# One ring of 1 MiB weight slots, expert sets written out, gate and up as two passes

### What does this kernel compute?

```python
D_MODEL, SEQ, DEPTH = 1024, 256, 2
N_GROUPS, EXPERTS_PER_GROUP, EXPERT_FF = 4, 8, 256

def hierarchical_moe(hs, ...):
    # top-1 group, then top-2 experts in it; combine: (tokens, 32 experts)
    hg = einsum('sd,edf->sef', hs, w_gate)
    hu = einsum('sd,edf->sef', hs, w_up)
    act = silu(hg) * hu * combine[..., None]
    return einsum('sef,efd->sd', act, w_down)

for l in range(DEPTH):
    proj = rms_norm(x, norm1_g[l]) @ w_in[l]              # 1024 x 3072
    o_da, o_sb = diff_attention(...), stick_breaking_attention(...)
    x = x + concatenate([o_da, o_sb], -1) @ w_out[l]      # 1024 x 1024
    x = x + hierarchical_moe(rms_norm(x, norm2_g[l]), ...)
```

### Which lines change?

All weights go through one buffer of 19 slots of 1 MiB. The input blocks are loaded as two halves of 1 MiB each. Expert weights follow one list per layer: gate of four lanes, up of four lanes, down of four lanes, set after set, each into the slot of the part 19 places ahead of it, as soon as `gu_used` (gate and up of that set) or `dn_used` (its down) says so. The loops over sets are written out in the program of each engine. Gate and up are two passes of 256 columns each, into two banks, and VectorE waits for the up pass only at the last of its four steps. In a set with a second round, that round's tokens are gathered before the first gate/up, and its gate and up follow behind those of the first round. The last set no longer gathers a following one. The core of the diff (load side, TensorE's passes, order within a set):

```diff
+SLOT = 2048
+PLAIN = 13
+SLOT_STAGE, SLOT_VALUES, SLOT_SCRATCH = 13, 14, 15
+SLOTS_W = 19
+PARTS = 3 * LANES
+GATE, UP, DOWN = range(3)
+
+GIVEN = [3, 4, 5, 6, 7, "stage", 8, 9, 10, 11, "values", "s16", "s17", "s18", "s15", 12, 13, 14, 15]
+SHARED = {"stage": SLOT_STAGE, "values": SLOT_VALUES, "s15": 15, "s16": 16, "s17": 17, "s18": 18}
...
-        wbuf = sb("wbuf", [P, (SLOTS_W + 1) * SLOT + SLOT // 2])
-        dnbuf = sb("dnbuf", [P, LANES, FC * D])
+        wbuf = sb("wbuf", [P, SLOTS_W * SLOT])
...
+            def wait_part_used(l, n):
+                used = dn_used if n % PARTS // LANES == DOWN else gu_used
+                sp_.wait_ge(used, l * SETS + n // PARTS + 1)
+
...
+                for half in range(2):
+                    m = 2 * i + half
+                    if m >= PLAIN:
+                        sp_.wait_ge(proj_ps, l * 12 + tile_number((m - PLAIN) // 2, TT - 1))
+                    elif l > 0:
+                        wait_part_used(l - 1, last_part_in(m))
+                    at = block_slots(l, i)[half]
+                    sp_.dma_start(slot(at).rearrange("p (k c) -> p k c", c=HALF),
...
-            def load_rest(l, g, parity):
-                sp_.wait_ge(slot_used, g * LANES + (l * UNITS + BLOCKS))
-                load_gate(l, g, parity, 3)
...
-                    load_gu(l, g + 1, 1 - parity, 0)
...
-                    sp_.wait_ge(dn_used, g + l * SETS)
-                    for j in range(LANES):
-                        load_dn(l, g, j)
-                    load_gu(l, g + 1, 1 - parity, 1)
-                    load_gu(l, g + 1, 1 - parity, 2)
-                    load_up(l, g + 1, 1 - parity, 3)
...
+            def load_part(l, n):
+                g, kind, j = n // PARTS, n % PARTS // LANES, n % LANES
+                if n < SLOTS_W:
+                    wait_given(l, n)
                 else:
...
+                    wait_part_used(l, n - SLOTS_W)
+                at = expert_slot(l, n)
+                sp_.dma_start(slot(at), (w_gate_e, w_up_e, w_down_e)[kind][l * EXPERTS + g * LANES + j])\
+                   .then_inc(slot_in[at], 16)
...
+            def expert_pass(bank, half, src, l, g, kind):
+                for k in range(KC):
+                    for j in range(LANES):
+                        w = slot(expert_slot(l, part(g, kind, j))).rearrange("p (k f) -> p k f", k=KC)
+                        last = MM(ps[bank][j * SLOTS:(j + 1) * SLOTS, half], src[:, k, j * SLOTS:(j + 1) * SLOTS],
+                                  w[:, k, :], start=(k == 0), stop=(k == KC - 1))
+                return last
+
+            def wait_parts(l, g, kind):
+                for j in range(LANES):
+                    n = part(g, kind, j)
+                    wait_slot(pe, l, "expert", n, 0, expert_slot(l, n))
+
+            def gate_up(s, n, half, src, l, g):
                 pe.wait_ge(s["hg_d"], n)
                 pe.wait_ge(s["hg_a"], n)
-                for k in range(KC):
-                    for j in range(LANES):
-                        gate, up = 2 * lane_slot(l, parity, j), up_at(l, parity, j) * 2 // SLOT
-                        MM(ps[2][j * SLOTS:(j + 1) * SLOTS, :].rearrange("p (a f) -> p a f", a=2),
-                           src[:, k, j * SLOTS:(j + 1) * SLOTS], halves[:, gate:up + 1:up - gate, k, :],
-                           start=(k == 0), stop=(k == KC - 1))
-                pe.drain().then_inc(s["gu_ps"], 1)
-
-            def transpose_act(s, n):
+                wait_parts(l, g, GATE)
+                expert_pass(GATE_BANK, half, src, l, g, GATE)
+                pe.drain().then_inc(s["gate_ps"], 1)
+                wait_parts(l, g, UP)
+                expert_pass(UP_BANK, half, src, l, g, UP)
+                pe.drain().then_inc(s["up_ps"], 1)
...
-            def expert_set(l, g, parity, last):
-                for j in range(LANES):
-                    pe.wait_ge(gu_in[parity][j], g * 16 + (l * SETS + 2 - parity) * 16)
-                gate_up(first, g + (l * GATHERS + 1), hgT, l, parity)
-                most = pe.value_load(cnt[0:1, bass.ds(g, 1)], min_val=0, max_val=SEQ)
-                n = pe.snap(g + l * SETS + 1)
-                with pe.If(most <= SLOTS):
-                    pe.sem_inc(slot_used, LANES)
-                following = pe.snap(g + l * GATHERS + 2)
-                gather(first, following)
-
-                pe.wait_ge(x_moe, g + (l * SETS + 1))
-                pe.wait_ge(x_more, g * MORE + (l * SETS * MORE + 1))
-                pe.wait_ge(first["selwT_out"], g + (l * GATHERS + 1))
-                transpose_weights(first, following, 6)
-                transpose_act(first, n)
-
-                def early(m):
-                    pe.wait_ge(first["hg_d"], g + (l * GATHERS + 2))
-                    pe.wait_ge(first["hg_a"], g + (l * GATHERS + 2))
-                    gather(more, m, sel_more)
-                    transpose_weights(more, m, 7, selw_more)
-                    gate_up(more, m, hgT_more, l, parity)
-                    pe.wait_ge(more["selwT_out"], m)
-                    with pe.If(most <= 2 * SLOTS):
-                        pe.sem_inc(slot_used, LANES)
+            def expert_set(l, g, most):
+                n = l * SETS + g + 1
+                m = (n - 1) * MORE + 1
 
                 def late(m):
-                    pe.wait_ge(more["actT_out"], m)
-                    pe.wait_ge(x_moe0, n)
-                    down(more, l, last)
-                    with pe.If(most <= 2 * SLOTS):
-                        pe.sem_inc(dn_used, 1)
-                    pe.wait_ge(x_moe, g + (l * SETS + 2))
+                    pe.wait_ge(x_moe, n + 1)
+                    transpose_act(more, m, more_half)
+                    down(more, m, l, g)
                     scatter(more, m, selwT_more)
 
...
+                with pe.If(most > SLOTS):
+                    pe.wait_ge(first["hg_d"], n)
+                    pe.wait_ge(first["hg_a"], n)
+                    pe.wait_ge(x_moe, n)
+                    pe.wait_ge(x_more, m)
+                    gather(more, m, sel_more)
+                    transpose_weights(more, m, more_half, selw_more)
+                gate_up(first, n, first_half, hgT, l, g)
+                with pe.If(most > SLOTS):
+                    pe.wait_ge(first["act_out"], n)
+                    gate_up(more, m, more_half, hgT_more, l, g)
                     pe.wait_ge(more["selwT_out"], m)
-                    scatter(more, m, selwT_more)
-
-                second_round_early(pe, g + l * SETS, most, early)
-                for j in range(LANES):
-                    if last:
-                        pe.wait_ge(dn_last_in[j], (l + 1) * 16)
-                    else:
-                        pe.wait_ge(dn_in[j], g * 16 + (l * (SETS - 1) + 1) * 16)
-                pe.wait_ge(first["actT_out"], n)
-                down(first, l, last)
+                with pe.If(most <= 2 * SLOTS):
+                    pe.sem_inc(gu_used, 1)
+                if g + 1 < SETS:
+                    gather(first, n + 1)
+                    pe.wait_ge(x_moe, n)
+                    pe.wait_ge(x_more, m)
+                    pe.wait_ge(first["selwT_out"], n)
+                    transpose_weights(first, n + 1, first_half)
+                else:
+                    pe.wait_ge(x_moe, n)
+                    pe.wait_ge(x_more, m)
+                transpose_act(first, n, first_half)
+                down(first, n, l, g)
                 with pe.If(most <= SLOTS):
                     pe.sem_inc(dn_used, 1)
+                if g + 1 < SETS:
+                    pe.wait_ge(first["selwT_out"], n + 1)
+                scatter(first, n, selwT2[g % 2])
+                further_rounds(pe, m, most, late, whole, PE_MORE)
                 with pe.If(most > SLOTS):
-                    transpose_act(more, pe.snap(g * MORE + (l * SETS * MORE + 1)))
-                pe.wait_ge(first["selwT_out"], g + (l * GATHERS + 2))
-                scatter(first, n, selwT2[parity])
-                further_rounds(pe, g + l * SETS, most, late, whole, PE_MORE)
-                with pe.If(most > 2 * SLOTS):
-                    pe.sem_inc(slot_used, LANES)
+                    with pe.If(most > 2 * SLOTS):
+                        pe.sem_inc(gu_used, 1)
                     pe.sem_inc(dn_used, 1)
 
...
-                gather(first, l * GATHERS + 1)
-                transpose_weights(first, l * GATHERS + 1, 6)
+                gather(first, l * SETS + 1)
+                transpose_weights(first, l * SETS + 1, first_half)
                 pe.wait_ge(routed, l + 1)
-
-
-                with pe.Fori(0, SETS // 2 - 1) as pair:
-                    expert_set(l, pe.snap(pair * 2), 0, False)
-                    expert_set(l, pe.snap(pair * 2 + 1), 1, False)
-                with pe.Fori(SETS // 2 - 1, SETS // 2) as pair:
-                    expert_set(l, pe.snap(pair * 2), 0, False)
-                    expert_set(l, pe.snap(pair * 2 + 1), 1, True)
+                for g in range(SETS):
```

(159 more changed lines are left out.)

131 lines of the change are left out of this document (45 added, 86 removed).

### What does the profiler show before the change?

The page is one execution under the profiler, slowest core; times in us unless marked ns, Lnnn a source line. Parts: engine busy times, 40 slices in busy tenths (PEclk is TensorE's granted clock), DMA queues, the critical chain, the costliest instruction groups (busy, mean ns, idle before and its releaser), DMA issues.

```text
span 841.8 us, 10581 instructions
## 1 busy us (share of the span) xinstructions
PE 687.6 (82%) x3752; PEld 345.9 (41%) x3753; DVE 311.0 (37%) x692; ACT 124.0 (15%) x302; POOL 9.0 (1%) x19
## 2 busy tenths in 40 slices
PE   7998999887667688688799989997874874787885
PEld 4445465553332333242344545647331331333423
DVE  0337622443322424333324463425332332334333
ACT  3115521100000000000031343211000000000100
POOL 0000000010000000000010000000000000000000
PEclk8999999989979989999999999998987997999999
DMA  8795036829999999987397221492599999999531
GB/s 288 249 388 201 0 140 268 341 16 373 420 418 415 420 422 420 420 345 297 111 347 280 106 95 33 178 425 114 195 421 418 362 420 419 392 422 420 230 163 52
DMA packets 49809, 240.81 MB, mean 286 GB/s; under 512 B 7425, under 2 KB 7713, under 8 KB 25153
## 3 DMA queue, kind: packets, MB, share of 16 engines
q1 hardware_dynamic: 49120, 238.61, 70.9%
q0 software_dynamic: 608, 0.99, 1.0%
HBM read 238.54 MB, written 1.05 MB: 285 GB/s over the span
## 4 chain that ended last, share of the span: by engine, by line
PE 64%; issue 16%; DMA 5%; DVE 4%; PEldq 4%; ACT 2%; PEld 2%; DVEq 1%; ACTq 1%; SPq 0%
PE bank L1014 18%; PE bank L1159 16%; PE bank L1140 8%; PE bank L1112 7%; PE bank L1185 6%; DMA wbuf<-in_w_gate 4%; PEldq L1178 4%; PE bank L1071 1%; PE bank L1058 1%; DMA wbuf<-in_w_in 1%; ACT qkT L533 1%; PEld bank L1176 1%; PE bank L1176 1%; PE bank L1091 1%; PE bank L1084 1%
## 5 line engine op out<-in xcount | busy, mean ns | idle before, releaser
L1159 PE MATMUL bank<-wbuf,qkT 128*32 128x512 f32 x1024 | 135.1, 681 | 72.7 <-issue 65.9
L1014 PE MATMUL bank<-wbuf,hTbuf 128*128 128x512 f32 x384 | 170.8, 601 | 1.6 <-DMA wbuf<-in_w_in 1.1
L1014 PEld LDWEIGHTS bank<-wbuf,hTbuf 128*128 128x128 f32 x384 | 72.9, 193 | 90.5 <-issue 88.9
L1159 PEld LDWEIGHTS bank<-wbuf,qkT 128*32 128x32 f32 x1024 | 40.3, 123 | 165.0 <-issue 163.4
L1140 PE MATMUL bank<-qkT,xn 128*128 128x128 f32 x576 | 71.3, 284 | 20.2 <-issue 20.2
L1140 PEld LDWEIGHTS bank<-qkT,xn 128*128 128x128 f32 x576 | 68.4, 198 | 34.6 <-issue 34.6
L787 DVE TENSOR_TENSOR x_sb<-x_sb,bank 128x512 f32<-128x512 f32 x72 | 46.3, 684 | 77.1 <-PE bank L1185 77.1
L1176 PE MATMUL bank<-dnbuf,qkT 128*32 128x512 f32 x512 | 61.6, 597 | 10.9 <-DVE qkT L776 7.3
L764 DVE TENSOR_SCALAR qkT<-qkT 128x256 f32<-128x256 f32 x18 | 5.3, 294 | 145.6 <-ACT qkT L529 145.6
L1112 PE MATMUL bank<-wbuf,hTbuf 128*128 128x512 f32 x128 | 56.0, 593 | 0.0
L529 ACT ACTIVATE qkT<-bank 128x256 f32<-128x256 f32 x18 | 6.9, 385 | 276.7 <-PEq L1162 276.7
(11 more groups left out here) (187 smaller groups left out, 584.5 us busy)
## 6 DMA issues: line engine op xcount, KB each, us to landing
wbuf<-in_w_gate SPq DMA_DIRECT2D x64, 1024.0 KB, 13.4
wbuf<-in_w_up SPq DMA_DIRECT2D x64, 1024.0 KB, 18.2
dnbuf<-in_w_down SPq DMA_DIRECT2D x56, 1024.0 KB, 12.1
wbuf<-in_w_in SPq DMA_DIRECT2D x10, 2048.0 KB, 19.3
wbuf<-in_w_out SPq DMA_DIRECT2D x4, 2048.0 KB, 18.4
wbuf<-in_w_down SPq DMA_DIRECT2D x8, 1024.0 KB, 12.1
wbuf<-in_w_in SPq DMA_DIRECT2D x4, 1024.0 KB, 9.1
x_sb<-in_x SPq DMA_DIRECT2D x2, 512.0 KB, 4.9
```

The lines of the kernel that those rows point to most:

```text
L1014: last = MM(ps[PROJ_BANK[i][t]][:, :], hT[:, k, t * P:(t + 1) * P], w[:, k, :], start=(k == 0), stop=(k == KC - 1))
L1159: MM(ps[2][j * SLOTS:(j + 1) * SLOTS, :].rearrange("p (a f) -> p a f", a=2), src[:, k, j * SLOTS:(j + 1) * SLOTS], halves[:, gate:up + 1:u ...
```

### How fast was the old version?

| what | before |
|---|---|
| time, median of 3 (lowest to highest) | 853.59 us (851.2 to 855.09) |
| the profiled execution, its time / its span | 843.71 / 841.8 us |
| TensorE busy | 687.6 us, 82% |
| VectorE / ScalarE busy | 311.0 / 124.0 us |
| loads of gate, up, down | 64 of 1 MiB each |
| HBM read | 238.54 MB, 285 GB/s over the span |
| slices of 40: highest / the level of most in the experts | 425 / about 420 GB/s |
| experts of layer 0 / layer 1, first to last gate/up and scatter | about 179 to 420 / 589 to 835 us |

### What was expected?

The prediction took weight transfers to bound the expert stretch and a serial TensorE chain the tail. Gains of 28 + 20 = 48 us, less 12 for passes and 10 for code, net about 26: 853.6 becomes 828 us, range 806 to 858.

### What happened to the run time?

The kernel now needs 5.9% more time.

The changed kernel takes 901.09 us (median of 10 runs, 897.65 to 906.99) where the kernel before takes 852.33 us beside it: a ratio of 1.0588, 95% interval 1.055 to 1.0625. It is 5.9% slower; 828 us was forecast.

A forecast was written before the change was run, and what follows sets the result against it.

The forecast's parts named there:

- the expert stretch was bound by the weights: Expert stretch, layer 1: TensorE busy 122.87 of 177 us, transfers running at 93% and 382 GB/s.
- TensorE had about 24 us of work to a set: Expert sets: TensorE needs about 24 us for one, its weights 30 us at 420 GB/s.
- its term for code and branches: Whole kernel: written-out code with its more numerous branches put at 10 us of cost.
- 48 less 12: Whole kernel: gross gain 28 + 20 = 48 us; two gate/up passes cost 12 us in all.
- forecast up to 16: Layer 1 expert stretch: 67.6 MB at 420 GB/s is 161 of 177 us, so up to 16 us can go.
- forecast 10: Tail behind the last weights, about 74 us long: 10 us less per layer.
- half-width passes would not stay at 108 ns a record: Gate/up passes: half-width records expected at about 70 ns each, against 110 ns for full 512-column records.
- the 70 ns expected: Half-width gate/up records: about 70 ns each, making a round 9 us against 7.07 us.
- not 2: Gate/up split in two passes: 2 us more in each of three rounds per tail, 12 us in all.
- dear passes: Gate/up rival: pairs stay at 108 ns, tail rounds cost 42 us, about 864 us; slower overall had chance 0.22.

The follow-up runs named there:

- one or the other: Changed kernel, TensorE's program only: without third and later rounds, 862.8 us; or without the second round's early code in all sets but set 6, 860.93 us.

### Why was the prediction wrong?

**The main cause.** The changed kernel is slower because TensorE stands still at the code of token rounds that it does not take. In all sets but one per layer only the first round runs, yet each set's program holds the second round and the later ones, and TensorE has to get past them. With that code, the dead code below, left out of TensorE's program alone, and everything else of the change in place, the kernel took 817.57 us instead of 901.09: 83.5 us less, about 6 us for each of the 14 sets, and 0.9586 (0.9533 to 0.9638) of the kernel before.

**How it does that.** Two things come together. The idle time before a set's gate pass grew to 5.6 to 8.7 us in layer 1 (2.4 us without the dead code). And behind that pause TensorE's granted clock lies at the lower of its two levels, 1.2 GHz: the windows view of the changed kernel, with the columns as headed, shows a scatter, the pause behind it, the first 3 us of the gate pass, and the rest.

```profile
core 0: us, PE busy (x) PEld busy (x) DVE busy (x) ACT busy (x) POOL busy (x), PEclk, DMA share, GB/s
734.30:738.00 3.70, 3.67 (x8) 1.42 (x8) 1.28 (x2) 0.00 (x0) 0.00 (x0) 1.00 1.02 430
738.00:746.40 8.40, 0.00 (x0) 0.00 (x0) 2.65 (x10) 0.00 (x0) 0.00 (x0) 0.68 1.01 417
746.40:749.50 3.10, 3.03 (x32) 1.65 (x36) 0.00 (x0) 0.00 (x0) 0.00 (x0) 0.50 1.03 425
749.50:752.50 3.00, 2.98 (x40) 1.44 (x32) 0.00 (x0) 0.00 (x0) 0.00 (x0) 0.70 0.86 355
```

The pass takes 6.01 us in place of 3.66. The profiled execution without the dead code is 78.6 us shorter: TensorE is idle for 55 us less, and its matmuls take 23 us less (677.7 against 701.1 us busy). A set of 24.1 us becomes one of 28 to 37 us, mostly longer than the 30 us of its weights, so the bound changes over from the transfers to TensorE; and as the slots are released by TensorE, the transfers slow with it: up to set 6's gate pass from 389 to 361 GB/s in layer 0 and from 382 to 368 in layer 1.

**Why it stands still.** It waits at branches for instructions. The trace records the branches of each engine. The lines give their durations (ns: least, median, most) at the test behind a set's scatter: ScalarE, TensorE and VectorE in the changed kernel, then TensorE in the kernel before with its loops written out, and TensorE in the kernel before.

```profile
L326 ACTq COMPARE_BRANCH  x18: 34/45/45, 195.0 to 885.6; - x18
L326 PEldq COMPARE_BRANCH  x18: 68/5970/6992, 195.7 to 886.4; - x18
L326 DVEq COMPARE_BRANCH  x18: 43/56/56, 200.8 to 891.4; - x18
```

```profile
L316 PEldq COMPARE_BRANCH  x16: 65/5939/6252, 198.5 to 827.1; - x16
```

```profile
L316 PEldq COMPARE_BRANCH  x16: 65/4233/6606, 197.9 to 831.2; - x16
```

In the changed kernel 23 of TensorE's 104 branches last over 1 us. Each of these ends 1.3 to 1.6 us after a packet of 16 KiB on the instruction queue has come in, and none of the other 81, all under 0.5 us, holds such a packet. So the long branches wait for their fetch. The first 3.7 us of the branch behind the scatter run beside the scatter's matmuls; over the whole kernel TensorE stood for 66 us in branches with no matmul running, and for 5 us with the dead code gone. The packets and the times go together: 88 packets and 901.1 us in the changed kernel, 43 and 817.6 with both parts of the dead code gone, 64 and 862.8 or 70 and 860.9 with one or the other. The weights' traffic makes a fetch longer: with it cut to 112 GB/s in layer 1, in one run, the mean idle time before the gate pass fell from 7.0 to 4.3 us, and behind the scatter the packet began 1.4 to 2.8 us after the branch in place of 3.5 to 4.2. The Trainium skill says in Runtime: NRT & Kernel Launch, section Instruction fetch mechanics, that the sequencer fetches ahead in blocks of 16 KiB, in sequence only, and that a taken branch out of what is loaded has to wait for its block. The trace agrees with the size of the block and with the wait: branches that otherwise take under 0.5 us took 1.1 to 7.0. What one such wait costs the page does not say.

**What the prediction had right.**
- That the expert stretch was bound by the weights, and that TensorE had about 24 us of work to a set: with the dead code gone a set takes 24.1 us while its weights are there, and then TensorE does wait for up weights, 18.7 us in all.
- That the change could gain: with the dead code gone it is 36.4 us faster than the kernel before on the same chip (853.96 to 817.57). The forecast's sum without its term for code and branches, 48 less 12, comes to the same 36 us, but that is luck, as its terms did not hold one by one. In the two profiled executions the expert stretches are 22 us shorter: 11.4 us up to set 6's gate pass in layer 1 (forecast up to 16) and 5.9 behind it (forecast 10); layer 0 gave only 4.8 of its 22. Nor is it shown that this gain is the ring's: the kernel before pays for jumps as well, and with only its loops written out it was 8.4 us shorter over the stretch that gave 11.4.
- That half-width passes would not stay at 108 ns a record: they take 57 ns, less than the 70 ns expected. A round costs 0.6 us more, not 2. The way to the slower side that was named, dear passes, did not happen, although its 864 us lies nearer to the result.

**The step that failed** is one term of the sum: "The written-out code with its more numerous branches I put at 10 us", for which no row and no reason was given. The code not taken cost the changed kernel 83.5 us. Writing out is not the dear part: the loops of the kernel before, written out, took 841.81 us, a ratio of 0.9888 (0.9855 to 0.9921). The branches are, and they were taken for a small fixed price. The trace of the kernel before could have told: its branch behind the scatter, in the last of the lines above, has a median of 4.2 us and takes up to 6.6. And a slack of only 6 us stood between TensorE's 24 us for a set and the weights' 30.

What made them dearer than in the kernel before is shown in part. The second pass doubled the gate/up code of every round not taken, but the branch behind the scatter did not grow by it: its median is 5.94 us in the kernel before, written out, and 5.97 in the changed kernel. New in the changed kernel is a test ahead of the gate pass, right behind that branch, which took 3.2 to 3.4 us in four of the 14 one-round sets, and the test behind the up pass took up to 2.1 us: the second round's place right behind the first cut its early code into two jumps instead of one. With no matmul running TensorE stood in branches for 66 us in the changed kernel and for 38 us in the kernel before, written out, 28 of the 58.8 us by which their profiled executions differ. The rest is not taken apart, why only some sets wait at the new tests is open, and the changed kernel with a single gate/up pass was not run.

### What carries over to other kernels?

Look at an engine's branches, and at the code that it has to jump over, not only at what it runs: code for rare cases stands in the way of the common one, and here it cost 83.5 us on TensorE and nothing measurable on VectorE and ScalarE. The time of a branch stands in the trace, though the views of busy time and of waits show it only as idle time without a reason, so a term for branches can be read from the kernel before. Splitting a pass into two cost TensorE only 0.6 us of 7 a round, as its half-width records took half the time, but it doubles the code of every branch that holds it. Before a change that fills the transfers' queue, ask how much slack the other engine has to the new bound (6 us a set here): pauses beyond it stop the loads that wait for that engine's slots.

### What did the runs show of the hardware that I had not expected?

- In the changed kernel a branch of TensorE took under 0.5 us or, where an instruction packet had to come in, 1.1 to 7.0 us; branches of ScalarE and VectorE at the test behind the scatter took 0.03 to 0.06 us. The idle time before the gate pass, 2.4 us without such branches, rose by about 2 us with the transfers at 112 GB/s and by about 5 us with them at 417 GB/s (means of 4.3 and 7.0 us).
- Shortening one jump can make another dearer: with the third rounds gone, the pause in the middle of a set went from 0.8 to 1.6 us up to 6.57 us.
- A pause is paid twice: after 8.4 us without a matmul the next 3 us of the gate pass ran at a granted clock of 0.50, 107 ns a record in place of 57.
